# Blockwise inverse of a delta-rule recurrence: which engine forms the correction and which writes the factors back

### Which function is being tuned?

```
def _wkv_step(S, inp):
    r, w, k, v, kk, bb = inp
    sa = jnp.einsum("bhij,bhj->bhi", S, kk)
    S = S * w[:, :, None, :] - sa[..., None] * bb[:, :, None, :] + v[..., None] * k[:, :, None, :]
    return S, jnp.einsum("bhij,bhj->bhi", S, r)
...
    wkv_t, y = lax.scan(_wkv_step, wkv0.astype(f32), xs)
...
# experts, for a block of 128 tokens
    u = expert_u[idx]
    v = expert_v[idx]
    act = jax.nn.gelu(jnp.einsum("thkd,td->thk", u, xt).astype(jnp.float32), approximate=False)
    return jnp.einsum("thk,thkd->td", (gate * act).astype(v.dtype), v)
```

### What was edited?

VectorE now forms I - P out of PSUM into the buffer that held P, at the position where ScalarE copied P. TensorE multiplies by that, with the same instructions, so that PSUM holds X(I - P) and (I - P)'Y, and ScalarE copies them out into X and Y, at the position where VectorE subtracted. The next level's mask moves one position down, behind I - P.

```diff
@@ ScalarE, recurrence @@
                 for n in range(NL):
-                    yield A + 9 + 4 * n
+                    yield A + 11 + 4 * n
                     for h in range(2):
-                        e.wait_ge(self.c_p[h], NL * C + n + 1)
-                        e.copy(self.Pm[h][:], bank[3 * h][:, 0:2, :]).then_inc(self.c_pby[h], 1)
+                        e.wait_ge(self.c_xy[h], NL * C + n + 1)
+                        part = slice(0 if n + 1 < NL else 2, 4)
+                        e.copy(self.XY[h][:, part, :], bank[1 + h][:, part, :]).then_inc(self.c_xyby[h], 1)
@@ VectorE, recurrence @@
                 for n in range(NL):
+                    yield A + 9 + 4 * n
+                    for h in range(2):
+                        e.wait_ge(self.c_p[h], NL * C + n + 1)
+                        e.tensor_tensor(self.Pm[h][:], two(self.ident[:], 2), bank[3 * h][:, 0:2, :], ALU.subtract
+                                        ).then_inc(self.c_pby[h], 1)
                     if n + 1 < NL:
-                        yield A + 9 + 4 * n
+                        yield A + 10 + 4 * n
                         level_mask(C, n + 1)
-                    yield A + 11 + 4 * n
-                    for h in range(2):
-                        e.wait_ge(self.c_xy[h], NL * C + n + 1)
-                        e.wait_ge(self.c_masked, 4 * (C + 1))
-                        if n:
-                            e.wait_ge(self.c_xyby[h], NL * C + n)
-                        part = slice(0 if n + 1 < NL else 2, 4)
-                        e.tensor_tensor(self.XY[h][:, part, :], self.XY[h][:, part, :], bank[1 + h][:, part, :],
-                                        ALU.subtract).then_inc(self.c_xyby[h], 1)
```

### What does the profiler show before the change?

The page is one execution under the profiler, slowest core; times in us unless marked ns, Lnnn a source line. Parts: engine busy times, 40 slices in busy tenths (PEclk is TensorE's granted clock), DMA queues, the critical chain, the costliest instruction groups (busy, mean ns, idle before and its releaser), DMA issues. The chain is left out here.

```text
span 4112.1 us, 43359 instructions
## 1 busy us (share of the span) xinstructions
PE 3197.3 (78%) x13269; PEld 2095.0 (51%) x13269; DVE 2885.7 (70%) x5996; ACT 1477.3 (36%) x3912; POOL 1489.6 (36%) x1346
## 2 busy tenths in 40 slices
PE   6766868886986988877888988857668878867666
PEld 5755547755643656455535666535235546432221
DVE  2423667646796989767887998667768777687676
ACT  3212443332354334423462345223442335233232
POOL 0101153112345643232346633323445452334443
PEclk8988989998998999988998999989788889998888
DMA  4167745789997899998998999999968989999998
GB/s 149 47 248 288 262 173 188 267 298 369 369 396 272 334 359 387 398 413 326 399 374 312 380 387 419 396 366 382 369 254 347 375 341 383 387 420 421 413 421 334
DMA packets 262970, 1379.87 MB, mean 336 GB/s; under 512 B 33913, under 2 KB 70521, under 8 KB 126402
## 3 DMA queue, kind: packets, MB, share of 16 engines
q0 software_dynamic: 152064, 1107.36, 67.3%
q1 hardware_dynamic: 110674, 269.74, 17.7%
HBM read 1345.31 MB, written 32.70 MB: 335 GB/s over the span
## 5 line engine op out<-in xcount | busy, mean ns | idle before, releaser
L2073 POOL DMA_INDIRECT ring<-in_uv_dram,expert_id x1056 | 1228.1, 1163 | 2468.5 <-PE acc L2301 1406.0
L2301 PE MATMUL acc<-ring,diag 128*128 128x512 f32 (+1 forms) x2616 | 1392.7, 672 | 436.8 <-ACT diag L2268 392.4
L2199 DVE CUSTOM_DVE_ANT_0 ring<-ring,h_tile 128x1024 f32<-128x1024 f32 x1056 | 1290.5, 1244 | 238.6 <-DMA ring<-in_uv_dram,expert_id 153.5
L2301 PEld LDWEIGHTS acc<-ring,diag 128*128 128x128 f32 (+1 forms) x2616 | 515.0, 209 | 1080.8 <-issue 541.0
L2098 DVE SCALAR_TENSOR_TENSOR y_dve<-ring,weights,y_dve 128x1024 f32<-128x1024 f32 x393 | 515.9, 1313 | 106.9 <-ACT weights L2256 97.0
L2252 ACT ACTIVATE acts<-dots 128x2 f32<-128x2 f32 x528 | 107.2, 203 | 693.2 <-DVE dots L2199 602.2
L807 PE MATMUL front<-hT,weights_in 128*128 128x257 f32 (+6 forms) x1600 | 306.9, 349 | 17.8 <-DVE hT L1525 10.5
L807 PEld LDWEIGHTS front<-hT,weights_in 128*128 128x128 f32 (+2 forms) x1600 | 265.7, 191 | 73.0 <-issue 24.9
L1118 PE MATMUL front<-h2T,weights_in 128*128 128x256 f32 (+2 forms) x1280 | 257.0, 357 | 57.6 <-DMA weights_in<-in_w_all_dram 56.9
L1118 PEld LDWEIGHTS front<-h2T,weights_in 128*128 128x128 f32 x1280 | 223.3, 203 | 99.8 <-issue 79.4
L2256 ACT ACTIVATE weights<-acts,gate 128x1 f32<-128x1 f32 x1056 | 254.1, 288 | 17.4
(11 more groups left out here) (347 smaller groups left out, 4089.9 us busy)
## 6 DMA issues: line engine op xcount, KB each, us to landing
weights_in<-in_w_all_dram SPq DMA_DIRECT2D x340, 512.0 KB, 8.1
ring<-in_uv_dram,expert_id POOLq DMA_INDIRECT x1056, 10.6
s_unit<-score_rows SPq DMA_DIRECT2D x66, 128.0 KB, 10.0
score_rows<-score_out SPq DMA_DIRECT2D x64, 128.0 KB, 9.4
sub_keys<-in_sub_keys_dram SPq DMA_DIRECT2D x5, 1024.0 KB, 17.3
h_tile<-in_final_g_dram SPq DMA_DIRECT2D x9, 512.0 KB, 7.9
x_rows<-in_x_dram SPq DMA_DIRECT2D x8, 512.0 KB, 12.1
x_rows<-x_rows SPq DMA_DIRECT2D x8, 512.0 KB, 8.4
```

The source lines that it names most:

```text
L2073: e.indirect_dma_start(out=self.ring[:, kk % RING, :], out_offset=None, in_=self.i["uv"], in_offset=bass.IndirectOffsetOnAxis(ap=self.idx[ ...
L2199: n = e.tensor_tensor_reduce(part, part, self.hrow[:, m % 2, :], 1.0, 0.0, ALU.mult, ALU.add, self.dot[:, z, k:k + 1])
L2301: z = e.matmul(self.acc[0:n, d, :], self.diag[:, (at - 1) % 4, 0:n], self.ring[:, kk % RING, D + d * 512:D + (d + 1) * 512], start=first, ...
```

### What were the times without the change?

| | |
|---|---|
| median of three runs | 4112.22 us (4112.18 to 4130.07) |
| the profiled execution | 4113.99 us, span 4112.1 us |
| busy: TensorE, VectorE, ScalarE, GpSimd | 78%, 70%, 36%, 36% |
| mean granted TensorE clock | 0.898 |
| HBM traffic over the span | 335 GB/s |

### What was expected?

The prediction took latency to bound the first two chunks and engine load, chiefly VectorE's, the other 14. Gains of 0.6 and 11 us, about 12 us, gave 4112 - 12 = 4100 us, range 4082 to 4114 in 8 of 10 cases.

### Did it help?

The edit hardly moved the run time (-0.23%).

The changed kernel took 4105.7 us, median of 12 runs, beside 4112.6 us for the kernel before, also of 12. The ratio is 0.9977, with a 95% interval from 0.9966 to 0.9988: 9.4 us faster, 5 to 14. Single runs spread over 29 us for the kernel before and over 24 us for the changed one, and the two medians lie 6.9 us apart. Timed again beside other kernels it took 4104.0 us, at a ratio of 0.9967 (0.9953 to 0.9981) to its own runs of the kernel before.

What follows compares the result with a forecast made beforehand.

Steps and rivals of the forecast that it cites:

- The loads: In the recurrence, VectorE loses 96.8 us of subtraction and gains 67 us; ScalarE rises by 27 us.
- The first two chunks, 0.6 us: No expert runs beside these chunks; each of ten levels gets 0.06 us shorter, 0.6 us in all.
- The third term: In the 14 chunks beside experts, somewhat under half of VectorE's 26 us less load shows as gain: 11 us.
- The way to a slower kernel that the prediction named: Beside experts VectorE waits behind P, holding back dot products: 0.5 us more in 70 levels, 4135 us; slower 0.08.
- VectorE at 93% in one stretch: VectorE is 93% busy in the middle of a recurrence stage beside experts (2262 to 2365), 76% in 617 to 720.
- ScalarE's added load: ScalarE's 27 us more copies are taken by its idle time; it stood 210 us waiting ahead of these copies.

### Why was the prediction right?

The forecast was 4100 us, 12 us less than before, with no difference beyond 0.5% as the likeliest; measured were 4105.7 us and a gain of 9.4 us (5 to 14). The time lies in the stated range of 4082 to 4114 us, and the direction and the size of the gain hold. Where the gain was supposed to fall doesn't, and in that the size was partly luck. The main cause, as far as it is shown: one block of the recurrence, with four of its sixteen chunks, got 11 us shorter, by the lighter VectorE load and by the new places of the hand-overs in about equal parts, with at most some 2.8 us of it, by estimate, from a higher granted TensorE clock.

**The loads were read rightly.** VectorE was to lose 96.8 us of subtraction and gain 67; it gained 63.9, and was busy 30.8 us less over the whole kernel, 2854.9 instead of 2885.7. ScalarE was to gain 27 us, and its group went from 59.6 to 86.7. An I - P took 417 ns and a full copy 586 ns, the durations borrowed from other operations of the same shapes.

**The first two chunks, 0.6 us, came out.** One level's way was forecast 0.06 us shorter, and a full step between two levels is 0.11 us shorter (3.17 against 3.28); with the first and last level of a chunk it is 0.33 us for five. In an execution of the changed kernel with an even clock the two chunks took 30.12 us each, against 30.44 and 30.45: 0.65 us in all.

**The third term, "somewhat under half of VectorE's relief beside experts, 11 us", had the right size, but for a reason that is only half of the truth.** With the change in the third block alone, four chunks of sixteen, the kernel took 4099.7 us, 0.34% less than before: a quarter of the change gives all of the gain. In the traces the recurrence of that block, from the start of VectorE's first masking multiplication to that of its last write of the state, goes from 223.4 to 212.8 us (212.4 where all blocks are changed); the fourth block, just as full of VectorE work (busy for 89 to 98% of each chunk, where the third has 84 to 98%), and the second, at 66 to 79%, keep their 208 and 160 us within 0.5 when they are changed. With a 128x512 multiplication added behind each of the third block's level masks, so that VectorE was as busy as before, the block took 218.4 us. So of the 10.6 us, 5.0 come with VectorE's load unchanged, from the new places of the two hand-overs in the engines' orders and the rest of the change, and 5.6 from the relief.

**TensorE's clock has a part in these lengths.** In the third block TensorE worked 17.8 us at the lower of its two levels (granted clock 0.50) before, 12.3 after, and 11.6 with the load given back. About half of such work is time lost (the experts' 128x512 product takes 1061 ns there and 592 at the upper level), so by estimate at most 2.8 of the 11.0 us between before and after, and at most 3.1 of the 5.0 that were put down to the places, are the clock's. What moved these stretches isn't shown; in other executions of the same code in this block they have the same lengths. In the block's fourth chunk the places' part stands without the clock: at the upper level throughout, the fifth level's product P starts 33.0 us into the chunk before, 29.5 with the change and VectorE's load given back, and 27.7 with the change.

**What the places do can be read in the third block's fourth chunk.** ScalarE before (its timeline): it reaches the copy of P early, waits 2.52 us for TensorE, and only then does the two table loads, the exponential and the gelu that stand behind it in its order.

```profile
1511.71 0.82 ACT L1379 COPY ch_p<-front 128x256 f32<-128x256 f32 x2 [2.52 <-PE front L989]
1512.55 1.28 ACT L2240 ACT_TABLE_LOAD   x1
1513.84 0.31 ACT L2240 ACTIVATE exp_s<-best_s,neg_max 128x16 f32<-128x16 f32 x1
...
1514.26 1.28 ACT L2252 ACT_TABLE_LOAD   x1
1515.55 0.20 ACT L2252 ACTIVATE acts<-dots 128x2 f32<-128x2 f32 x1
1515.79 0.48 ACT L2256 ACTIVATE weights<-acts,gate 128x1 f32<-128x1 f32 x2
1516.17 0.39 ACT L2268 ACTIVATE diag<-ident,weights 128x128 f32<-128x128 f32 x1
```

Both accumulations of the experts wait for these weights: TensorE 2.43 us and VectorE 1.39 us (their timelines). In TensorE's order the second level's product P, at 1518.43 us, stands right behind its accumulation.

```profile
1516.61 1.98 PE L2301 MATMUL acc<-ring,diag 128*128 128x512 f32 x4 [2.43 <-ACT diag L2268]
```

```profile
1516.30 1.28 DVE L2098 SCALAR_TENSOR_TENSOR y_dve<-ring,weights,y_dve 128x1024 f32<-128x1024 f32 x1 [1.39 <-ACT weights L2256]
```

After the change ScalarE's hand-over stands behind X and Y. The table loads and the gelu come first and fill the time in which P, X and Y aren't ready, and the copy then waits 0.15 us:

```profile
1506.82 1.28 ACT L2237 ACT_TABLE_LOAD   x1
...
1508.53 1.28 ACT L2249 ACT_TABLE_LOAD   x1
1509.82 0.20 ACT L2249 ACTIVATE acts<-dots 128x2 f32<-128x2 f32 x1
1510.06 0.48 ACT L2253 ACTIVATE weights<-acts,gate 128x1 f32<-128x1 f32 x2
1510.44 0.39 ACT L2265 ACTIVATE diag<-ident,weights 128x128 f32<-128x128 f32 x1
1510.99 0.59 ACT L1380 COPY ch_xy<-front 128x512 f32<-128x512 f32 x1 [0.15 <-PE front L999]
```

The second level's product P then starts 14.1 us into the chunk and not 16.7, with VectorE's load given back too. Over this chunk VectorE's work fell by 2.4 us and its idle time from 4.9 to 3.0 us. The order of events is read from two timelines; no run moved ScalarE's place alone.

The two table loads take 1.28 us each here, and the exponential starts at once behind the first. The Trainium skill (ScalarE: Activation LUTs, What ACT_TABLE_LOAD costs) gives 1283 ns for the load, which the trace confirms, and a drain of 1380 ns on top for every switch, which these rows don't show: the exponential starts 1.29 us after the load began, and the load 0.02 us after the copy ahead of it ended.

**Elsewhere the places gave nothing or cost.** With one more multiplication behind every level mask of the changed kernel, which gives VectorE its load back everywhere, the fourth block took 213.8 us against 207.9 before. So there the new places seem to cost some 6 us, and the relief paid them back; this is one execution, and that block's length differs by up to 1.4 us between kernels with the same code in it. The third chunk of the second block got 2.4 us longer (35.7 to 38.1), of which the clock can have a part (1.00 before, 0.96 after). The way to a slower kernel that the prediction named, VectorE held at P with dot products behind it, is real but small: its wait for TensorE at the hand-over rose from 47.1 to 56.6 us over the whole kernel, not by 35.

**How full an engine is didn't tell where relief counts.** The prediction leaned on VectorE at 93% in one stretch. Two chunks of the fourth block with VectorE at 97% and 98% gained 1.1 and 0.3 us from 2.2 and 2.8 us less work, and the last two of the third block, at 84% and 91%, gained 2.4 and 4.3 from 2.7 and 2.4 us less. The forecast credited 11 us for 26 us of relief, 0.42 us per us. One 128x512 multiplication more per level mask, 64 in all, made VectorE 36 us busier and the five blocks' recurrences 15.3 us longer, 0.43 us per us; as a mean of the lengths the credit was about right. For more load it is wrong: a second and a third such multiplication cost 51 and 40 us of whole time, the first 4.

**ScalarE's added load was taken as free, and probably wasn't.** With 40 us more copies on it, off the chain, the five blocks' recurrences got 8.2 us longer and the kernel took 4 to 7 us more, with an uncertainty that holds zero and a lower granted clock in one of the chunks that grew.

**Open.** Outside the recurrence, stretches of unchanged code differ by 5 us and more between executions, the one behind the first block together with the clock (400.5 us at 0.85, 405.7 at 0.82), so the whole times of the parts don't add up to that of the whole: 0.34% for the third block alone, 0.20% (0.07 to 0.33) for the other four, 0.23% and 0.33% for all. With the third block changed and VectorE's load given back the ratio to the kernel before was 0.9966 as without it, so the whole times don't confirm the 5.6 us of relief that the block lengths show. The kernel changed in all blocks but the third was faster than before by 3 to 14 us; whether the twelve other chunks give something that their block lengths, 2.9 us shorter together, don't show is not settled.

### To carry to other kernels

When in-order engines share a latency-bound loop with a throughput pipeline, a swap of two steps between engines moves the waits too: look at what stands behind the new and the old wait in each engine's order, since a wait placed ahead of another pipeline's small steps delays all of that pipeline. Price relief by a measured response (add a known operation, once and twice), and don't extend it: the first dose can fall into slack and the second be paid in full. Where single runs scatter more than the effect, compare the lengths of the changed stretches in the traces, with the granted clock beside each; here the stretch with the gain repeats within 0.4 us over executions and kernels with the same code in it, others within 2.3, while the whole scatters by 20.

### What did the hardware show that was not expected?

A ScalarE copy of 128x512 float32 out of SBUF took 622 ns and the same out of PSUM 586 ns (the durations of the two kinds in the kernel with the added ScalarE copy):

```profile
L1386 ACT COPY ch_apt<-ch_araw x64: 621/622/622, 129.5 to 3185.5; 128x512 f32<-128x512 f32 x64
L1394 ACT COPY ch_apt<-front x16: 585/585/586, 142.9 to 3192.8; 128x512 f32<-128x512 f32 x16
```

The Trainium skill (VectorE: DVE Perf Modes, The TRN2 errata) has ScalarE's fixed cost larger from SBUF than from PSUM, 224 against 172 cycles of 1.2 GHz; estimated from that page the two copies take 613 and 570 ns, and the trace agrees within 3%, with a difference of 36 ns where the page has 43.
